# Rows of two activation arrays padded from 386 to 400 columns in a hybrid decoder layer

### What does this kernel compute?

```python
u = rms_norm(h, norm_mix_g[l])
proj = jnp.einsum('bsd,de->bse', u, w_in[l])          # 18 tiles of 128 outputs
# gated convolution on one part of proj, sliding-window attention on the other
y = jnp.concatenate([rms_norm(y_conv, ...), rms_norm(y_attn, ...)], axis=-1)
h = h + jnp.einsum('bse,ed->bsd', y, w_out[l])        # 8 tiles

u = rms_norm(h, norm_ffn_g[l])
up = jnp.einsum('bsd,df->bsf', u, w_up[l])            # 44 tiles
up = causal_dwconv(up, ffn_conv_w[l]) + ffn_conv_b[l]
g, val = up[..., :D_FF], up[..., D_FF:]
h = h + jnp.einsum('bsf,fd->bsd', jax.nn.silu(g) * val, w_down[l])   # 8 tiles, 22 deep
```

### Which lines change?

The two arrays are allocated with rows of 400 columns in place of 386, and a view of the first 386 columns of each row takes the old name. Rows are then 1,600 bytes apart, where they were 1,544 bytes apart: 1,600 is 25 x 64, and 1,544 is 24 x 64 + 8. Each array grows by 8 x 14 x 4 = 448 bytes per partition, and what is allocated behind them moves by 448 or 896 bytes. No instruction is added or removed and no operand changes its shape.

```diff
 BIAS_AT = (5, 9)
 REL = 3 * P
+U_ROW = 400
...
         h = sb("h", [P, KD, T])
-        u_hi = sb("u_hi", [P, KD, TX], F32R)
-        u_lo = sb("u_lo", [P, KD, TX], F32R)
+        u_hi = sb("u_hi", [P, KD, U_ROW], F32R)[:, :, 0:TX]
+        u_lo = sb("u_lo", [P, KD, U_ROW], F32R)[:, :, 0:TX]
         g_at = nc.sbuf_base
```

### What does the profiler show before the change?

One profiled execution on the slowest core, in us unless ns is written; L12 is line 12 of the kernel. 1 busy time (PEld: TensorE's weight loads), 2 busy tenths in 40 slices (PEclk: granted clock), 3 DMA queues, 4 the chain that ended last, 5 costly groups with the idle time before them and its releaser, 6 DMA issues.

```text
span 320.4 us, 5964 instructions; the slowest of 8 cores (315.4 to 320.4 us)
## 1 busy us (share of the span) xinstructions
PE 301.8 (94%) x2373; PEld 293.0 (91%) x2373; DVE 238.5 (74%) x438; ACT 180.1 (56%) x319; POOL 67.9 (21%) x50
## 2 busy tenths in 40 slices
PE   8780899999998899999999999999999999999996
PEld 7660799998997899999999999999999999999996
DVE  3771467786969798599999999999999995455520
ACT  4863465773646576486666666666666654333310
POOL 2000000000000000074755647556465000000000
PEclk9798599999999999999999999999999999999999
DMA  7996523332344366346455554655556549777400
GB/s 163 251 209 204 196 88 113 131 105 93 97 161 140 131 195 200 133 155 226 154 201 185 195 194 153 191 192 183 194 157 178 177 137 307 200 203 203 137 16 18
DMA packets 17703, 52.61 MB, mean 164 GB/s; under 512 B 1891, under 2 KB 5260, under 8 KB 17676
## 3 DMA queue, kind: packets, MB, share of 16 engines
q1 hardware_dynamic: 17676, 52.23, 52.5%
HBM read 51.16 MB, written 1.06 MB: 163 GB/s over the span
## 4 chain that ended last, share of the span: by engine, by line
PE 86%; DMA 5%; DVE 3%; SPq 3%; ACT 1%; issue 1%; DVEq 0%
PE psum L477 27%; PE psum L479 26%; PE psum L478 26%; DMA w_raw<-w_main 3%; PE psum L606 2%; DMA bias_rows<-early 2%; SPq L426 1%; PE psum L492 1%; PE psum L564 1%; SPq L430 1%; PE psum L585 1%; DVE w_lo L376 1%; DVE scratch L988 0%; DVE g_lo L992 0%; ACT w_hi L702 0%
## 5 line engine op out<-in xcount | busy, mean ns | idle before, releaser
L477 PE MATMUL psum<-u_hi,w_hi 128*128 128x258 f32 (+2 forms) x496 | 146.8, 296 | 2.5 <-DVE u_lo L937 1.4
L479 PE MATMUL psum<-u_hi,w_lo 128*128 128x258 f32 (+2 forms) x496 | 142.4, 287 | 0.0
L478 PE MATMUL psum<-u_lo,w_hi 128*128 128x258 f32 (+2 forms) x496 | 141.9, 286 | 0.0
L702 ACT ACTIVATE w_hi<-w_raw 128x1024 fp32r<-128x1024 f32 (+1 forms) x91 | 94.0, 1034 | 44.0 <-PE psum L479 36.6
L376 POOL TENSOR_TENSOR w_lo<-w_raw,w_hi 128x512 fp32r<-128x512 f32 x40 | 66.1, 1673 | 178.8 <-ACT w_hi L702 178.8
L376 DVE TENSOR_TENSOR w_lo<-w_raw,w_hi 128x1024 fp32r<-128x1024 f32 (+1 forms) x71 | 84.2, 1190 | 22.4 <-ACT w_hi L702 22.3
L477 PEld LDWEIGHTS psum<-u_hi,w_hi 128*128 128x128 f32 x496 | 94.8, 191 | 5.7 <-DVE u_lo L937 2.4
L478 PEld LDWEIGHTS psum<-u_lo,w_hi 128*128 128x128 f32 x496 | 95.1, 192 | 0.7 <-issue 0.3
L479 PEld LDWEIGHTS psum<-u_hi,w_lo 128*128 128x128 f32 x496 | 94.8, 191 | 0.0
L477 PE MATMUL psum<-g_hi,w_hi 128*128 128x256 f32 (+1 forms) x240 | 67.6, 282 | 2.5 <-DVE w_lo L376 2.5
L479 PE MATMUL psum<-g_hi,w_lo 128*128 128x256 f32 (+1 forms) x240 | 67.2, 280 | 0.0
(11 more groups left out here) (120 smaller groups left out, 206.3 us busy)
## 6 DMA issues: line engine op xcount, KB each, us to landing
w_raw<-w_main SPq DMA_DIRECT2D x67, 512.0 KB, 3.4
w_raw<-w_down SPq DMA_DIRECT2D x16, 448.0 KB, 4.2
w_raw<-w_down SPq DMA_DIRECT2D x8, 512.0 KB, 3.9
w_raw<-w_main SPq DMA_DIRECT2D x6, 256.0 KB, 8.0
x_gains<-x SPq DMA_DIRECT2D x7, 193.0 KB, 7.2
bias<-bias_rows SPq DMA_DIRECT2D x2, 512.0 KB, 6.1
out<-h SPq DMA_DIRECT2D x8, 128.0 KB, 3.9
x_gains<-x SPq DMA_DIRECT2D x1, 197.0 KB, 4.0
```

Of the source, the lines that this page charges most:

```text
L477: pe.matmul(o, hi, a_hi, start=first, stop=False)
L478: pe.matmul(o, hi, a_lo, start=False, stop=False)
L479: return pe.matmul(o, lo, a_hi, start=False, stop=last)
L702: act.activation(w_hi[:, u % SLOTS, 0:n], w_raw[:, u % RAW_SLOTS, 0:n], ACT.Copy).then_inc(w_hi_done, 1)
```

### How fast was the old version?

| | before |
|---|---|
| median of three runs | 321.91 us (321.21 to 322.4) |
| the profiled execution's own time | 322.34 us |
| its span, slowest core (core 7) | 320.4 us |
| spans of the eight cores | 315.4 to 320.4 us |
| TensorE matmuls busy | 301.8 us (94%) x2373 |
| VectorE busy | 238.5 us (74%) |
| ScalarE busy | 180.1 us (56%) |
| GpSimd busy | 67.9 us (21%) |
| share of TensorE in the chain that ended last | 86% |
| matmuls with `u_hi` or `u_lo` | 3 x 496 |
| matmuls with `g_hi` or `g_lo` | 3 x 240 |

### Faster or slower?

The kernel needs nearly the same time, 0.36% more.

The change makes the kernel slower by a little: 322.50 us in the median, 321.24 us for the kernel before timed beside it, ratio 1.0036 with a 95% interval of 1.0025 to 1.0046, or about 1.2 us (0.0036 x 321.24). Medians are over 22 executions of each; the ratio leaves out those in which some cores ran at a reduced clock.

A forecast was written before the change was run, and what follows sets the result against it. The prediction took TensorE to bound the kernel where the change acts. Its one term, about 0 us from 1,488 matmuls, left the forecast at 321.8 us, with a range of 320.3 to 323.0 us.

The forecast's parts named there:

- I expect the pitch to stay: Up-projection: its matmuls, one every 119.0 ns, were to keep that spacing, as where a row begins would not matter.
- about 0 us from 1,488 matmuls: Matmuls reading the padded arrays: with their spacing unchanged, the end of the kernel was to move by about 0 us.
- five successive starts of one matmul: Up-projection, line 477: starts 0.35, 0.36, 0.37 and 0.35 us apart were taken to show that place has no visible effect.
- The count of 64-byte blocks: Reads of 258 columns (1,032 bytes) touch 17 blocks of 64 bytes from any of these places, so padding saves none.
- The sign for a gain: Down-projection at 116.5 ns a matmul: if place explained 1.7 ns, 2.5 us back, 319.4 us; faster by over 0.5%: 0.13.
- The slower rival: Tiles at one common place meet VectorE's and ScalarE's accesses: 2 ns per matmul, 3 us, 324.9 us; slower by over 0.5%: 0.06.

### Why was the prediction wrong?

The prediction was no change (321.8 us), with 81% on a time within half a per cent. The time did stay within half a per cent, but it moved clearly beyond its uncertainty: 0.36% slower, interval 0.25 to 0.46%. That 321.8 is only 0.7 us below the 322.50 measured is luck: it started from a median of three runs, 321.91 us, and the kernel before took 321.24 us over 22.

**The main cause.** The down-projection's matmuls start 118.66 ns apart in place of 116.67 (the pitch), on all eight cores, at full clock and with TensorE never idle. 528 matmuls times 2.0 ns is 1.06 us of the 1.2 us lost. This stage reads neither of the padded arrays. Two things set its pitch. One is where its activation arrays `g_hi` and `g_lo` lie, which moved by 896 bytes as they are allocated behind the padded ones. The other is the rhythm with which TensorE comes out of the up-projection, which depends on the padded rows and is then kept for hundreds of matmuls: the steps between starts repeat every four matmuls in the kernel before (466.67 ns) and every five in the changed one (593.33 ns). With the move alone the pitch was 117.34 ns (time against the kernel before 1.0007), with the rows alone (what lies behind moved by 1,024 bytes, so that it stood as before modulo 1,024) 120.00 (1.0052), with both 118.66 (1.0036): the two do not add. That the rhythm counts by itself is shown by seven extra matmuls, which moved no array and switched the pitch between 118.7 and 117.3 ns from tile to tile in the changed kernel, and between 116.7 and 117.8 in the kernel before.

**The step that failed: "I expect the pitch to stay", "about 0 us from 1,488 matmuls".** The prediction priced the 1,488 matmuls that read the padded arrays, and took the end of the kernel to stay with their pitch. The other 720, which read arrays behind them, were left out of the sum, although what lies behind was known to move; 528 of them cost 1.06 us. Padding an array is also a move of all that follows it. For the 1,488 themselves the sum did come out near nothing, but by cancelling: the stage of the projections and attention lost 0.21 us and the up-projection gained 0.26.

**The evidence read too coarsely.** The prediction took five successive starts of one matmul, 0.35, 0.36, 0.37 and 0.35 us apart, as equal within the rounding of the clock. They were not. The traces stamp starts to the nanosecond, and in the kernel before the eight 128-channel tiles of one unit of the up-projection take, on core 1, 366, 355, 363, 357, 355, 360, 350 and 368 ns for their three matmuls (the 23rd unit), and the same in the units around it to within 1 ns. With rows of 400 they take 355, 365, 357 and 356 ns, twice over, wherever `g_hi` lies. The period of four fits rows that are 1,600 bytes apart, as four of them are 25 x 256 bytes. So place mattered in the very rows quoted; it only nearly cancelled over the eight: 2,874 ns a unit before, 2,866 after.

**The count of 64-byte blocks.** The prediction argued that padding saves no block, as 17 are touched from any start. The count was right, but blocks are not what costs: with `g_hi` put on a multiple of 64 bytes a row of it touches 16 in place of 17, and the down-projection's pitch was 119.98 ns, as slow as any measured, for 1.0038 in time.

**The sign for a gain.** The prediction saw the down-projection run 2.5 ns a matmul faster than the up-projection, counted in windows (from starts it is 3.1 ns, 119.7 against 116.67), and gave a shared place a chance to give back up to 2.5 us, or else blamed the busier VectorE and GpSimd. The up-projection gained 0.26 us of it. The other engines are a poor explanation: with the rows alone changed, the down-projection went from 116.67 to 120.00 ns a matmul while, from 256 to 312 us on core 1, VectorE was busy for 25.1 us against 27.7 and GpSimd not at all in either. The Trainium skill, SBUF — State Buffer, section "SBUF: two separate sides", says that TensorE has read ports of its own and waits for no other engine there; by that rule the explanation by load drops out, and the run agrees.

**The slower rival** named all tiles at one common place colliding with VectorE's and ScalarE's accesses, at 2 ns for each of 1,488 matmuls. A cost of 2 ns did turn up, by coincidence, but for 528 other matmuls, and the padded arrays' own matmuls became faster in the up-projection. Only the stage of the projections and attention, whose projections read the same arrays partly from other columns, lost 0.21 us, and with the rows alone changed 0.23 (60.17 us against 59.94). Which of its matmuls lost it stays open. The output projection, which reads arrays inside `g_hi` and `g_lo`, lost 0.19 us; with only the move it lost 0.21 (26.88 us against 26.67), with only the rows nothing (26.65).

**What stays open.** Which hardware resource is shared is not shown, nor how a place or an entry leads to one cycle of starts and not another. That the padded rows set the rhythm at the entry rests on two pairs of kernels: with the place of `g_hi` and `g_lo` the same, modulo 1,024 or exactly, rows of 400 in place of 386 turned 116.67 ns into 120.00 and 117.34 into 118.66. With every array moved together by 128 bytes, `g_hi` stands 32 bytes past a multiple of 256, as in the changed kernel, but at its old distance from the weights. That kernel was run only on a chip whose clock fell; of the long full-clock stretches of its down-projection all but one ran at 116.6 to 116.8 ns and one at 117.8, values of the kernel before, and none at the 117.3 or 118.7 of the changed place. So the distances between the arrays more likely count than the address by itself.

### What carries over to other kernels?

In a stage where TensorE never idles, padding an array or adding one in front of others can change the speed of matmuls that read unrelated arrays, here by 0 to 2.9% of their pitch, and a cleaner alignment is not a faster one. Compare the pitch of every TensorE stage before and after, from starts and over hundreds of matmuls, before a difference of some tenths of a per cent is credited to the change that was meant. A variant that only moves the arrays behind, and one that only changes the rows, are cheap, but it takes both of them and the combination to see that such effects do not add.

### What did the runs show that was not expected?

- The pitch of 256-column matmuls was 116.67, 117.34, 118.66 or 120.00 ns by the kernel, the same on eight cores and through all eight output tiles, when every operand has the same shape. The steps between single starts repeat every four, five, five and one matmuls, in the same order.
- It is a state that is kept. With the rows alone changed the kernel held 120.00 ns over 528 matmuls at full clock; on a chip whose clock fell, three cores began at 120.0 and later full-clock stretches ran at 116.7 (on two cores 117.8) at the same addresses, with stretches at a granted clock of 0.81 in between. At 0.81 itself the pitch was 133.3 ns in all four kernels run there, wherever the arrays lay.
- The Trainium skill, TensorE: Matmul & The Clock Gate, section "Back-to-back issue gap", gives N / 2.4 + 2.5 ns for an isolated matmul, by which 256 columns would take an estimated 109.2 ns, and says that beside weight loads the spacing is set by both operations. The stream here has a weight load for every matmul and is 7.5 to 10.8 ns above that figure for an isolated matmul; the measurement decides.
- All the places tried meet the rule of the Trainium skill, SBUF — State Buffer, section "Operand start alignment", that an operand starts at a multiple of its element size, which the section calls a matter of legality, not speed. Among such places the speed differed here by up to 3.33 ns a matmul.
